# Transposing and scaling the next expert pair's rows ahead of the down projection of the pair before

## The chip, the cores and the metric

The kernel runs on one core of a Trainium2 chip. The metric is device time in microseconds; each profile below is of one execution. The engines are TensorE (PE; its weight loads are PEld), VectorE (DVE), ScalarE (ACT), GpSimd (POOL) and SyncE (SP). SP only issues DMAs here, and POOL issues the indirect ones.

## The reference, cut to what matters

Two decoder layers over 512 tokens of width 1024 in float32. Each layer is a mixer (attention) and then a mixture of 32 SwiGLU experts, of which each token uses two. The part that matters here, for one expert `e` of width 256:

```python
t = rmsnorm(h, ffn_norm)            # (512, 1024)
a = t @ w_gate[e]                   # (512, 256)
u = t @ w_up[e]
act = silu(a) * u * gates[:, e]     # zero for tokens not routed to e
y += act @ w_down[e]                # (512, 1024)
```

The output is the rows `h + y` of the last layer, normalised once more.

## The kernel before, in words

After the routing of a layer the kernel knows for each expert a list of up to 64 tokens (a further loop takes care of more). It works on pairs of experts: `NP = 16` pairs in a layer, 64 rows of each expert, so 128 rows of a pair stand on the 128 partitions. `p` is the pair, and "round p" is one turn of the loop over p in `experts`, which PE, ACT and DVE each run in their own instruction stream and which semaphores tie together.

The data of a pair goes this way:

1. POOL gathers its 128 rows of h (4 KB each) with an indirect DMA into one of three buffers `Xg[p % 3]` (L676, helper `gather`). The buffer of pair p is used again by pair p+3, so `expert_rows` on POOL waits for the end of `finish(p)` and then issues the gather of pair p+3, and right behind it the scatter of pair p.
2. `rows_to_columns(p)` on PE: waits for the gather (`s_g`), then 8 transposes of the rows into two PSUM banks (helper `transpose_rows`, L1039).
3. `columns_out(p)` on DVE: two multiplications by the gain, PSUM to the buffers `XT` (helper `rows_in`, L1757), each after its half of the transposes.
4. `gates(p)`, `ups(p)` on PE: 32 matmuls each (helper `product`, L1050). `gates(p)` waits for the weights and, by `s_xte`, for `columns_out(p)`.
5. ACT makes the silu (L1398), DVE multiplies it with the ups and the routing weight (`hidden`, L1752), PE transposes the result (`hidden_transposes`, L1056), ACT copies it out (L1401).
6. `finish(p)` on PE, one round later: the down projection, 16 matmuls of 512 columns (helper `down`, L1065), into banks 5 and 6. It waits by `s_ye` for DVE's `finish` of the pair before, which empties these banks.
7. `finish(lay, p)` on DVE: two instructions (L1776) take the down result plus, for rows that say so, the pair's own input rows out of PSUM into a single buffer `Y`. Ahead of them DVE waits until the scatter of the pair before has landed (`s_sc`), since it reads the same `Y`. For the last two pairs of a layer the result stays on the chip in buffers of its own, and no scatter follows.
8. POOL scatters `Y` by an indirect DMA to the tensor `expert_rows` in DRAM (L681).

Meanwhile SP loads the weights, two experts of 3 MB each per round, into buffers that come free as `s_gate`, `s_gu` and `s_y` rise (L452 gates and ups, L460 downs); eight gate/up slots and seven down slots are reached in advance. The pairs 12 to 15 of a layer use four of the gate/up slots only, so the loads of pairs 14 and 15 wait for the gates of pairs 12 and 13.

The order of the work in a round is written out by hand, one list for PE and one for DVE; nothing is reordered later.

Of the kernel before, what the change touches and what calls it, by code (L numbers as in the profile page):

```python
# [33 lines left out]
NP = NE // 2  # L34
# [57 lines left out]
def trunk(nc, x, attn_norm, ffn_norm, final_norm, e_w_in, e_b_f, e_w_out, o_w_in, o_q_norm, o_kv_norm,  # L92
# [87 lines left out]
    with ctx:  # L180
# [235 lines left out]
        def expert_slot(lay, e):  # L416

            w, d = SLOT_W[lay][slot_of(e)], SLOT_D[down_of(e)]
            name = ("expert", NE * lay + e)
            return GATE_UP[w], BUF[d], landed(w, name), landed(d, name)  # L420

        def ups_landed(lay, p):

            users = [q for q in range(NP) if slot_of(2 * q) == slot_of(2 * p)]
            return s_up[slot_of(2 * p) // 2], 32 * (len(users) * lay + users.index(p) + 1)
# [359 lines left out]
        def _(pe):  # L785
# [243 lines left out]
            def weights_to_slots(lay):  # L1029
                pe.wait_ge(s_wf, lay + 1)  # L1030
                for n in range(2 * C):
                    last = nc.tensor.matmul(bank[7][:, 160:224], rank_hot32[:, n, :],
                                            wfacts[:, n, :, :].rearrange("p q e -> p (q e)"),
                                            start=(n == 0), stop=(n == 2 * C - 1))
                last.then_inc(s_ws, 1)

            def transpose_rows(src, half):
                for k in range(4):
                    last = nc.tensor.transpose(bank[half][:, 128 * k:128 * k + 128],  # L1039
                                               src.rearrange("p (x k) -> p k x", k=KD)[:, 4 * half + k, :], ident)  # L1040
                return last

            def product(b, tiles, ready):

                for k in range(KD):
                    if k % 4 == 0:
                        ready(k // 4)
                    for a, w in enumerate(tiles):
                        at = slice(64 * a, 64 * a + 64)
                        last = nc.tensor.matmul(bank[b][at, 0:256], XT[k // 4][:, k % 4, at], w[:, 256 * k:256 * k + 256],  # L1050
                                                start=(k == 0), stop=(k == KD - 1))
                return last

            def hidden_transposes():
                for c in range(2):
                    last = nc.tensor.transpose(bank[4][:, 128 * c:128 * c + 128],  # L1056
                                               hid.rearrange("p (x c) -> p c x", c=2)[:, c, :], ident)
                return last

            def down(c, hT, tiles):  # L1060
                for half in range(2):
                    for a, d in enumerate(tiles):
                        at = slice(64 * a, 64 * a + 64)
                        col = DM * c + 512 * half
                        last = nc.tensor.matmul(bank[5 + half][at, :], hT[:, 128 * c + 64 * a:128 * c + 64 * a + 64],  # L1065
                                                d[:, col:col + 512], start=(c == 0), stop=(c == 1))
                return last
# [10 lines left out]
            def experts(lay):  # L1078
                base = NP * lay

                def rows_to_columns(p):
                    pe.wait_ge(s_g[p % 3], 16 * (GATHERS[p % 3] * lay + p // 3 + 1))
                    for half in range(2):
                        transpose_rows(Xg[p % 3], half).then_inc(s_xt, 1)

                def pair_slots(p):
                    return [expert_slot(lay, e) for e in (2 * p, 2 * p + 1)]

                def gates(p):
                    pair = pair_slots(p)  # L1090
                    for slot in pair:
                        pe.wait_ge(*slot[2])
                    product(2, [slot[0][0] for slot in pair], lambda half: pe.wait_ge(s_xte, 2 * (base + p) + half + 1))\
                        .then_inc(s_gate, 1)

                def ups(p):
                    pair = pair_slots(p)
                    pe.wait_ge(*ups_landed(lay, p))
                    product(3, [slot[0][1] for slot in pair], lambda half: None).then_inc(s_gu, 1)

                def downs_ready(p):
                    pe.wait_ge(s_hte, base + p + 1)
                    for slot in pair_slots(p):
                        pe.wait_ge(*slot[3])
                    if base + p:
                        pe.wait_ge(s_ye, base + p)

                def finish(p):
                    downs_ready(p)
                    tiles = [slot[1] for slot in pair_slots(p)]  # L1110
                    down(0, hT, tiles)
                    down(1, hT, tiles).then_inc(s_y, 1)

                rows_to_columns(0)
                for p in range(NP):
                    gates(p)
                    if p == 0:
                        weights_to_slots(lay)
                    ups(p)
                    if p:  # L1120
                        finish(p - 1)
                    if p + 1 < NP:
                        rows_to_columns(p + 1)
                    pe.wait_ge(s_hid, base + p + 1)
                    hidden_transposes().then_inc(s_ht, 1)

# [360 lines left out]
        def _(dve):  # L1487
# [3 lines left out]
            def then(ins):  # L1491

                order[0] += 1
                ins.then_inc(s_dv, 1)
                dve.wait_ge(s_dv, order[0])
# [207 lines left out]
            def spread_ranks(lay):  # L1703
                for k in range(2):
                    ins = nc.vector.tensor_tensor(rank_hot32[:, C * k:C * k + C, :],
                                                  cst[:, C_RANK:C_RANK + 128].unsqueeze(1).to_broadcast([128, C, 128]),
                                                  rpos[k].unsqueeze(2).to_broadcast([128, C, 128]), ALU.is_equal)
                ins.then_inc(s_wf, 1)
# [42 lines left out]
            def hidden(rows, weight, done):  # L1751
                nc.vector.scalar_tensor_tensor(hid[rows, :], bank[3][rows, 0:256], weight, sil[rows, :],  # L1752
                                               ALU.mult, ALU.mult).then_inc(done, 1)

            def rows_in(half, done):

                nc.vector.tensor_tensor(XT[half], bank[half][:, :].rearrange("p (k t) -> p k t", k=4),  # L1757
                                        rows_gain[:, 4 * half:4 * half + 4].unsqueeze(2).to_broadcast([128, 4, 128]),
                                        ALU.mult).then_inc(done, 1)
# [20 lines left out]
            def experts(lay):  # L1780
                base = NP * lay

                def columns_out(p):
                    for half in range(2):
                        dve.wait_ge(s_xt, 2 * (base + p) + half + 1)
                        rows_in(half, s_xte)

                columns_out(0)
                spread_ranks(lay)
                for p in range(NP):  # L1790
                    if p == 0:
                        dve.wait_ge(s_ws, 2 * lay + 2)
                        slot_weights(rtab, 192).then_inc(s_wt, 1)
                        then(slot_weights(wtab, 160))
                    dve.wait_ge(s_sil, base + p + 1)
                    dve.wait_ge(s_gu, base + p + 1)
                    hidden(slice(0, 128), wtab[:, p:p + 1], s_hid)
                    if p:
                        finish(lay, p - 1)
                    if p + 1 < NP:  # L1800
                        columns_out(p + 1)
                    if p == 1:
                        records(lay)
                    if 1 <= p <= 4:
                        list_further_tiles(lay, p - 1)
                    if p == 13:
                        dve.wait_ge(s_pos, 16 * (lay + 1))
                        for j in range(2):
                            ins = nc.vector.tensor_scalar(late_hot[:, j, :], token_row, late_tok[:, j:j + 1],
                                                          float(S // 2), ALU.subtract, ALU.is_equal)  # L1810
                        ins.then_inc(s_hot, 1)
# [176 lines left out]
```

## Time and profile before

| | us |
|---|---|
| median of 3 runs | 1120.27 (1119.33 to 1123.97) |
| the profiled execution, its own time | 1119.33 |
| its span, first to last instruction | 1117.3 |
| PE busy | 1023.6 (92%) |
| DVE busy | 379.6 (34%) |
| expert rounds of layer 0 (gates of pair 0 to down of pair 14) | 349 to 565 |
| expert rounds of layer 1 | 869 to 1084 |

The span leaves out 2.03 us of the execution's own time. Times in the profile count from the first instruction. In the chain of work that ended last each piece has its start, its length and its name; a DMA piece runs from the start of its issue to its landing.

### The profile page before, as it was taken

The numbers are of one execution on the slowest core, as the hardware profiler recorded it, in microseconds if no ns is written. First come the engines' busy times: TensorE is split into PE (matmuls) and PEld (weight loads), VectorE is DVE, ScalarE is ACT, GpSimd is POOL, SyncE is SP. The second block draws the span as 40 slices with busy tenths as digits, with TensorE's granted clock in tenths as the row PEclk, the third lists the DMA queues.
The fourth block names the chain that finished last, engine by engine and source line by source line (L and its number), as shares of the span: only waits on it lengthen the run. The fifth ranks groups of instructions, "written<-read, shape, count | busy, mean of one in ns | idle before, by whom it ended". The sixth has DMA issues, their size and how long they took to land.

```text
span 1117.3 us, 13016 instructions
## 1 busy us (share of the span) xinstructions
PE 1023.6 (92%) x5184; PEld 591.2 (53%) x5184; DVE 379.6 (34%) x1102; ACT 233.9 (21%) x605; POOL 90.6 (8%) x101
## 2 busy tenths in 40 slices
PE   5999999999998898989898998899999888889886
PEld 3344644455455565656544647536455655556552
DVE  3122721344155322222224216548136332222214
ACT  3121710244011000000012216537111100000012
POOL 2000000000001111111101000000101011111100
PEclk9999999999999999999999999999999999999999
DMA  9521107956228999999999220023634899999983
GB/s 328 220 89 60 76 2 201 229 211 226 100 76 321 418 420 419 420 420 388 368 349 310 76 75 1 10 76 152 232 132 171 318 421 420 419 420 420 416 331 154
DMA packets 63262, 276.41 MB, mean 247 GB/s; under 512 B 12635, under 2 KB 17227, under 8 KB 38619
## 3 DMA queue, kind: packets, MB, share of 16 engines
q1 hardware_dynamic: 53088, 256.95, 60.1%
q0 software_dynamic: 10112, 18.61, 4.8%
q8 instruction: 42, 0.69, 0.2%
q14 instruction: 20, 0.16, 0.0%
HBM read 261.94 MB, written 29.39 MB: 261 GB/s over the span
## 4 chain that ended last, share of the span: by engine, by line
PE 67%; DMA 18%; DVE 8%; issue 2%; ACT 2%; POOL 2%; DVEq 0%; POOLq 0%; ACTq 0%
DMA expert_rows<-K,small 17%; PE bank L837 13%; PE bank L927 10%; PE bank L1050 10%; PE bank L849 9%; PE bank L868 5%; PE bank L1065 4%; DVE K L1776 4%; PE bank L879 3%; PE bank L1073 3%; PE bank L895 2%; PE bank L1235 2%; POOL K L676 2%; PE bank L961 1%; ACT P L1361 1%
## 5 line engine op out<-in xcount | busy, mean ns | idle before, releaser
L837 PE MATMUL bank<-hnT,W 128*128 128x512 f32 x336 | 145.1, 593 | 0.8 <-ACT hnT L1327 0.8
L837 PEld LDWEIGHTS bank<-hnT,W 128*128 128x128 f32 x336 | 63.5, 190 | 80.5 <-issue 79.5
L1065 PE MATMUL bank<-D,PT 128*64 128x512 f32 x416 | 102.0, 593 | 2.3 <-DVE K L1776 2.3
L1050 PE MATMUL bank<-W,PT 128*64 128x256 f32 x640 | 80.1, 391 | 23.5 <-DVE PT L1757 23.5
L1752 DVE SCALAR_TENSOR_TENSOR PT<-bank,small,PT 128x256 f32<-128x256 f32 x32 | 15.5, 484 | 210.5 <-PE bank L1050 210.5
L1776 DVE SCALAR_TENSOR_TENSOR K<-K,small,bank 128x512 f32<-128x512 f32 x64 | 45.0, 745 | 116.2 <-DMA expert_rows<-K,small 69.8
L1050 PE MATMUL bank<-W,cst 128*64 128x256 f32 x640 | 77.9, 382 | 0.0
L868 PE MATMUL bank<-K,Q 128*128 128x256 f32 (+3 forms) x256 | 70.5, 417 | 6.1 <-ACT K L1346 3.4
L1050 PEld LDWEIGHTS bank<-W,PT 128*64 128x64 f32 x640 | 53.4, 139 | 39.8 <-issue 26.8
L849 PE MATMUL bank<-W,hnT 128*128 128x512 f32 (+2 forms) x256 | 71.4, 440 | 0.0
L1361 ACT ACTIVATE P<-P,nm 128x256 f32<-128x256 f32 (+3 forms) x128 | 68.2, 535 | 14.6 <-DVE nm L1544 14.1
L676 POOL DMA_INDIRECT K<-rows,small x32 | 32.8, 1025 | 450.2 <-DVE K L1776 300.4
L1050 PEld LDWEIGHTS bank<-W,cst 128*64 128x64 f32 x640 | 55.7, 139 | 14.9
L1401 ACT ACTIVATE PT<-bank 128x256 f32<-128x256 f32 x32 | 12.3, 384 | 238.4 <-PE bank L1056 238.4
L1065 PEld LDWEIGHTS bank<-D,PT 128*64 128x64 f32 x416 | 36.9, 137 | 45.3 <-issue 40.6
L927 PE MATMUL bank<-K,oT 128*128 128x512 f32 x128 | 58.7, 599 | 0.0
L849 PEld LDWEIGHTS bank<-W,hnT 128*128 128x128 f32 x256 | 40.4, 190 | 31.1 <-issue 31.1
L927 PE MATMUL bank<-Q,oT 128*128 128x512 f32 x128 | 55.4, 593 | 1.4 <-ACT oT L1377 1.4
L868 PEld LDWEIGHTS bank<-K,Q 128*128 128x128 f32 x256 | 40.6, 190 | 21.8 <-DVE nm L1544 6.3
L1544 DVE CUSTOM_DVE_ANT_0 P<-bank,cst 128x128 f32<-128x128 f32 (+1 forms) x96 | 46.1, 489 | 15.0 <-PE bank L868 13.8
L1398 ACT ACTIVATE PT<-bank,small 128x256 f32<-128x256 f32 x32 | 15.2, 474 | 156.0 <-PE bank L1050 154.0
L1039 PEld LDWEIGHTS bank<-cst,K 128*128 128x128 f32 x256 | 31.0, 193 | 26.2 <-issue 22.7
(245 smaller groups left out, 1430.1 us busy)
## 6 DMA issues: line engine op xcount, KB each, us to landing
D<-in_moe_w_down SPq DMA_DIRECT2D x48, 1024.0 KB, 16.8
W<-in_moe_w_gate SPq DMA_DIRECT2D x40, 1024.0 KB
W<-in_moe_w_up SPq DMA_DIRECT2D x40, 1024.0 KB
hnT<-in_moe_w_down SPq DMA_DIRECT2D x12, 1024.0 KB, 15.6
W<-in_e_w_in SPq DMA_DIRECT2D x5, 2048.0 KB
expert_rows<-K SPq DMA_DIRECT2D x2, 4096.0 KB, 34.5
V<-in_moe_w_gate SPq DMA_DIRECT2D x6, 1024.0 KB
Q<-in_moe_w_gate SPq DMA_DIRECT2D x6, 1024.0 KB
```

The source lines that it names most:

```text
L676: pool.indirect_dma_start(out=dst, out_offset=None, in_=h_dram[lay], in_offset=bass.IndirectOffsetOnAxis(ap=idx_col, axis=0), bounds_check ...
L837: last = nc.tensor.matmul(b[:, :], w[:, k, 128 * fb:128 * fb + 128], hnT[:, k, :], start=(k == 0), stop=(k == KD - 1))
L849: last = nc.tensor.matmul(b[:, at:at + width], hnT[:, k, 128 * c:128 * c + 128], w[:, k, c0:c0 + width], start=(k == 0), stop=(k == KD - 1))
L868: nc.tensor.matmul(bank[b % 3][:, 0:n], Q[:, u, 128 * i:128 * i + 128], K[:, kv, k0:k0 + n], start=True, stop=True).then_inc(s_qk, 1)
L879: last = nc.tensor.transpose(bank[pt_bank[j]][:, 128 * a:128 * a + 128], P[:, u % 2, at:at + 128], ident)
L927: last = nc.tensor.matmul(bank[g % 2][:, :], oT[:, c, k, :], w_out[half][:, k, :], start=(k == 0), stop=(k == KD - 1))
L1050: last = nc.tensor.matmul(bank[b][at, 0:256], XT[k // 4][:, k % 4, at], w[:, 256 * k:256 * k + 256], start=(k == 0), stop=(k == KD - 1))
L1065: last = nc.tensor.matmul(bank[5 + half][at, :], hT[:, 128 * c + 64 * a:128 * c + 64 * a + 64], d[:, col:col + 512], start=(c == 0), stop= ...
L1073: last = nc.tensor.matmul(bank[late_bank[c][half]][:, :], late_hot[:, p - LATE[0], 128 * c:128 * c + 128], late_y[p][:, 512 * half:512 * h ...
L1361: nc.scalar.activation(blk, blk, ACT.Exp, bias=nm[:, b % 8:b % 8 + 1], scale=-1.0, accum_out=den[:, b % 8:b % 8 + 1]).then_inc(s_exp, 1)
L1544: nc.vector.tensor_tensor_reduce(out=P[:, u % 2, p_col(f, i):p_col(f, i) + n], in0=bank[b % 3][:, 0:n], in1=cst[:, at + width - n:at + wid ...
L1776: ins = nc.vector.scalar_tensor_tensor(dst[:, at], Xg[p % 3][:, at], own[:, p:p + 1], bank[5 + half][:, :], ALU.mult, ALU.add)
```

## The change

In both lists the step for the next pair's rows moves up by one place. On PE, `rows_to_columns(p + 1)` stands ahead of `finish(p - 1)` and so right behind `ups(p)`. On DVE, `columns_out(p + 1)` stands ahead of `finish(lay, p - 1)` and so right behind `hidden`. Nothing is added or removed.

```diff
@@ PE, experts @@
                     ups(p)
+                    if p + 1 < NP:
+                        rows_to_columns(p + 1)
                     if p:
                         finish(p - 1)
-                    if p + 1 < NP:
-                        rows_to_columns(p + 1)
                     pe.wait_ge(s_hid, base + p + 1)
                     hidden_transposes().then_inc(s_ht, 1)
@@ DVE, experts @@
                     hidden(slice(0, 128), wtab[:, p:p + 1], s_hid)
+                    if p + 1 < NP:
+                        columns_out(p + 1)
                     if p:
                         finish(lay, p - 1)
-                    if p + 1 < NP:
-                        columns_out(p + 1)
                     if p == 1:
                         records(lay)
```

## Rows read from the trace of the kernel before

**Rows 1.** Page: TensorE's busy time, and the chain by line.
```profile
PE 1023.6 (92%) x5184; PEld 591.2 (53%) x5184; DVE 379.6 (34%) x1102; ACT 233.9 (21%) x605; POOL 90.6 (8%) x101
...
DMA expert_rows<-K,small 17%; PE bank L837 13%; PE bank L927 10%; PE bank L1050 10%; PE bank L849 9%; PE bank L868 5%; PE bank L1065 4%; DVE K L1776 4%; PE bank L879 3%; PE bank L1073 3%; PE bank L895 2%; PE bank L1235 2%; POOL K L676 2%; PE bank L961 1%; ACT P L1361 1%
```

**Rows 2.** Chain in order of time, round held by a scatter: start, us, what.
```profile
401.24 1.42 DVE K L1776 x2
...
402.92 1.02 POOL K L676
...
404.24 10.04 DMA expert_rows<-K,small
...
414.37 1.42 DVE K L1776 x2
```

**Rows 3.** Timeline of PE, round not held: start, us, op [idle before].
```profile
506.73 3.63 PE L1065 MATMUL bank<-D,PT 128*64 128x512 f32 x16
510.29 1.16 PE L1039 MATMUL bank<-cst,K 128*128 128x128 f32 x8
511.29 0.40 PE L1056 MATMUL bank<-cst,PT 128*128 128x128 f32 x2
512.57 1.95 PE L1050 MATMUL bank<-W,PT 128*64 128x256 f32 x16 [0.88 <-DVE PT L1757]
...
519.50 3.63 PE L1065 MATMUL bank<-D,PT 128*64 128x512 f32 x16
```

**Rows 4.** Timeline of DVE: finishes that open and close the rounds counted.
```profile
370.41 1.41 DVE L1776 SCALAR_TENSOR_TENSOR K<-K,small,bank 128x512 f32<-128x512 f32 x2 [2.87 <-PE bank L1065]
...
386.06 1.40 DVE L1776 SCALAR_TENSOR_TENSOR K<-K,small,bank 128x512 f32<-128x512 f32 x2 [5.75 <-DMA expert_rows<-K,small]
...
551.87 1.41 DVE L1776 SCALAR_TENSOR_TENSOR K<-K,small,bank 128x512 f32<-128x512 f32 x2 [2.88 <-PE bank L1065]
...
890.62 1.41 DVE L1776 SCALAR_TENSOR_TENSOR K<-K,small,bank 128x512 f32<-128x512 f32 x2 [2.87 <-PE bank L1065]
904.11 1.41 DVE L1776 SCALAR_TENSOR_TENSOR K<-K,small,bank 128x512 f32<-128x512 f32 x2 [3.58 <-DMA expert_rows<-K,small]
...
1071.36 1.41 DVE L1776 SCALAR_TENSOR_TENSOR K<-K,small,bank 128x512 f32<-128x512 f32 x2 [3.82 <-DMA expert_rows<-K,small]
```

**Rows 5.** Landings: L676 at 345, in 372:560, in 892:1062; L681 in 372:560.
```profile
DMA to landing us min/median/max: 4.2/4.2/4.2
...
DMA to landing us min/median/max: 7.9/8.0/9.5
...
DMA to landing us min/median/max: 7.7/8.1/9.3
...
DMA to landing us min/median/max: 6.1/10.1/11.8
```

**Rows 6.** Timeline of PE: first matmuls of gates after waits.
```profile
388.22 0.66 PE L1050 MATMUL bank<-V,PT 128*64 128x256 f32 x1 [3.77 <-DVE PT L1757]
...
920.58 1.95 PE L1050 MATMUL bank<-W,PT 128*64 128x256 f32 x16 [2.42 <-DVE PT L1757]
...
1058.14 3.11 PE L1050 MATMUL bank<-W,PT 128*64 128x256 f32 x16 [2.01 <-DVE PT L1757]
1073.52 1.95 PE L1050 MATMUL bank<-W,PT 128*64 128x256 f32 x16 [1.81 <-DVE PT L1757]
```

**Rows 7.** Chain in order of time: gates and ups of two rounds.
```profile
430.38 8.81 PE bank L1050 x64
...
499.80 7.13 PE bank L1050 x64
```

**Rows 8.** Windows: us, busy (x) of PE, PEld, DVE, ACT, POOL; PEclk, DMA, GB/s.
```profile
388.20:393.00 4.80, 4.78 (x24) 3.08 (x26) 1.35 (x4) 0.00 (x0) 2.00 (x2) 0.50 1.01 424
...
360.00:510.00 150.00, 134.59 (x980) 88.49 (x977) 36.32 (x74) 9.09 (x22) 20.69 (x20) 0.95 1.01 419
510.00:520.00 10.00, 9.12 (x80) 7.03 (x80) 2.80 (x5) 0.86 (x2) 2.65 (x3) 1.00 0.91 332
```

## The prediction

> **What bounds the kernel now.** I read the page first. PE is busy 92% of the span, but the largest single piece of the chain that ended last is not PE's: 17%, some 190 us, is the DMA that scatters expert rows [rows 1]. Next the chain in order of time, to see how a scatter gets on it [rows 2]: DVE's finish starts at 401.24, POOL starts the gather at 402.92 and the scatter at 404.24, the scatter lands at 414.28 and the next finish starts at 414.37. That is a closed loop of 13.13 us in which PE has no part: one buffer `Y`, one scatter in flight. In this kernel DVE's `columns_out` stands behind that finish, and the next `gates` behind `columns_out`, so PE is held too.
>
> Then the timeline of PE in a round that no scatter holds [rows 3]: down at 506.73, the row transposes at 510.29, the hidden transposes at 511.29 (0.40 long), 0.88 of waiting for DVE, gates at 512.57, the next down at 519.50. So gates and ups take 6.93, down 3.56, the row transposes 1.00, the whole round 12.77, of which PE works 11.9.
>
> Last, the timeline of DVE over a layer [rows 4]. From the second finish of a layer to its 14th there are 12 periods: 165.81 us in layer 0 (386.06 to 551.87) and 167.25 in layer 1 (904.11 to 1071.36), 13.9 each. The stage thus sits between PE's own 12.77 and a scatter loop of 13 to 14.
>
> **What the edit takes away.** No instruction is added or removed. Two waits leave the path to `gates`. The 0.88 goes: `columns_out(p+1)` now runs on DVE during `down(p-1)`, its cover being 3.5 us of PE work against two instructions of 0.68 each; with that cover gone it would cost the 0.88 again. And a late scatter no longer delays `columns_out`, only `finish` and the down after it. With nothing else late a round would be the 11.9 of PE's work, or the scatter loop if that is longer.
>
> **What it adds.** `rows_to_columns(p+1)` waits for the gather of pair p+1. POOL issues that gather when `finish(p-2)` is done, one round earlier; before, a `down` stood between that moment and the wait, now none does. Queued behind this wait on PE are `down(p-1)`, the hidden transposes and the next gates; for `down(p-1)` waits DVE's `finish(p-1)`, and for that POOL, with the gather of pair p+2 and the scatter of pair p-1. On DVE, `columns_out(p+1)` waits for the same transposes, and `finish(p-1)` behind it. So there is a new closed loop, finish, gather, transposes, down, finish:
>
> - start of finish to start of the gather's issue: 402.92 - 401.24 = 1.68 [rows 2]
> - issue to landing: the trace of before has 8 landings of this stage that can be read, with medians of 8.0 and 8.1, extremes 7.7 and 9.5 and a mean of 8.3 [rows 5]. I take 8.3. These gathers run at DMA engines that are full (419 GB/s); the one of the stage's start, in a lighter stretch, landed in 4.2.
> - landing to the waiting engine: 0.09, as the scatter's [rows 2]
> - transposes 1.00 and down 3.49 to the next finish (the end of the chain's down piece and its hand-over) [rows 3]
>
> The sum is 6.26 + 8.3 = 14.56 us, longer than PE's 11.9, than the scatter loop (the scatter lands about 3.2 us after its gather, while transposes and down take 4.5) and than the 13.9 of now. PE then idles 14.56 - 11.9 = 2.7 us a round, in one piece, ahead of the transposes.
>
> *A rule against it.* The trace says 7.7 to 9.5 us for a gather of 128 rows of 4 KB [rows 5]. The Trainium skill (DMA: Bandwidth & Descriptors, section on the anatomy of a DMA of the SWDGE path) gives 2.0 us plus the bytes over 436 GB/s; as an estimate from that page this is 3.2 us for 512 KB. The loop would be 9.5 us by it and hidden behind PE's work. The rows under load do not agree with it.
>
> **TensorE's clock.** A stretch after a wait can run at half clock: after the 3.77 us wait at 388.22 the granted clock was 0.50 (1.2 GHz) in 388.2 to 393 [rows 6, 8]. In the 26 waits ahead of gates after the first down I find nine of 1.93 us or more (the first at 388.22, the last at 1058.14); in seven of them the gates and ups then took longer, mostly 8.81 for 7.13, so 1.68 lost [rows 6, 7]; the one at 920.58 is one of the two that lost nothing. After the nine waits between 1.10 and 1.81 (the last and longest at 1073.52) nothing was lost [rows 6]. A wait of 2.7 is of the first kind. Its bounds are nothing and 1.68; what comes behind it now is transposes and down, 4.5 us of work inside the new loop. I take 0.8 x 1.68 = 1.35, since seven of nine fell and this wait is longer than most of them. The round becomes 15.9.
>
> **Where the new loop does not bind.** Over 360 to 510 the DMA engines are full; in 510 to 520 they move 332 GB/s, since all loads up to pair 13 are there and those of pair 14 await the gates of pair 12 [rows 8]. The same bytes go through, so this lull stays at about the same time, and a gather in it may take the 4.2 of a light stretch [rows 5], as one scatter landed in 6.1 [rows 5]. Then the loop is 6.26 + 4.2 = 10.5 and PE's 11.9 binds. I give two periods of each layer 12.3 (11.9 and something), the other ten 15.9: 183.6 us.
>
> **The sum,** against the profiled execution's 1119.33 us (span 1117.3 and 2.03 around it; the median of three, 1120.27, is 0.9 above it):
>
> - twelve periods: 183.6 - 165.81 = +17.8 in layer 0, 183.6 - 167.25 = +16.3 in layer 1
> - the way to the second finish. `down(0)` comes one set of transposes later (+1.0); then the first wait for a gather. In layer 0 the first finish goes from 370.41 to 371.4, and 1.68 + 8.3 + 0.09 + 1.00 + 3.49, with the clock's 1.68, put the second one at 387.7 instead of 386.06: +1.6. In layer 1 it is 891.6 and 907.9 instead of 904.11: +3.8 [rows 4]. Without the clock's part -0.1 and +2.1
> - the last full round, behind the 14th finish, has no row transposes and no 0.88 any more [rows 3]: -1.88, twice, -3.8
> - SP's loads that wait for a down are issued 1.0 us later against the ups. The queue is full then, so this costs nothing; with no backlog it costs at most that 1.0 for pair 14 and 15, covered by a lead of two rounds.
>
> 17.8 + 16.3 + 1.6 + 3.8 - 3.8 = +35.7, so 1155.0 us.
>
> **The rivals.**
>
> *A, forecast, 0.62: the gather loop binds and the clock mostly falls.* 1155.0; its own range is 1140 to 1170. The high end is the clock falling each time (16.24 a round: +6.8) and the lull not helping a gather (up to +14 for both layers), not both in full.
>
> *B, 0.18: the gather loop binds, the clock holds.* For it: two of the nine long waits lost nothing, and the matmuls ahead of the wait are now dense ones, not transposes. Ten periods of 14.56 and two of 12.3 are 170.2: +4.4 and +2.9; first rounds -0.1 and +2.1; less 3.8: +5.5, so 1125, with 1118 to 1136 around it (landings 0.4 to either side, 20 periods).
>
> *C, faster, 0.10: the gather is not late.* The step decides at a landing of 7.1 us: there the gather loop (6.26 + 7.1) equals a scatter loop of 13.35. Then only the scatter binds, and no longer PE through it: 24 periods of 13.35 for 13.88 are -12.7, the tails -3.8, so 1103. With landings as in the light stretch in each round PE's 11.9 would bind, near 1070. Against it stands that none of the eight landings was under 7.7, and that the engines stay full. The page's 3.2 us leads here.
>
> *D, no change, 0.06: the edit swaps one wait for an equal one.* The landings would be near 7.7, without a clock loss: 13.96 a round, 0.1 above now; 1118 to 1122.
>
> *E, 0.04: above 1170.* The waits for gathers grow as each late finish also makes the scatter late, which then shares the engines with the next gather.
>
> **How the numbers follow.** The time is A's. The range 1122 to 1170 leaves out C, most of D, E and a tail of B, together some 2 in 10. A difference of 0.5%, 5.6 us, is about what a measurement here tells from none. Faster: C and a little of D, 0.11. Same: most of D and the low end of B, 0.10. Slower: A, E and most of B, 0.79.
>
> **What would show it.** In the profile of the changed kernel: (1) PE waits ahead of L1039 on the DMA into K, some 2.5 to 3 us in about ten rounds of each layer, where before it was under 5 us in all; (2) ahead of L1050 no wait on DVE any more; (3) DVE's idle time ahead of L1776 is put down to PE and not to the scatter; the scatter leaves the chain and the gather enters it with some 20 x 8.3 us; (4) the finishes stand 15 to 16.5 us apart, and about 12 around 515; (5) the granted clock is at its lower level in transposes and down after these waits. I am wrong if gathers land in under 7 us, if the clock is not lost behind the new wait (then 1125), or if another wait, for weights, ends last.

## The result, and the profile after

The change made the kernel slower: 1176.49 us (median of 4 runs, 1173.72 to 1180.67) against 1121.05 for the kernel before beside it, a ratio of 1.0495 with a 95% interval of 1.0456 to 1.0534. The prediction was 1155 with a range of 1122 to 1170: the right side and the right mechanism, and 21 us short, outside the range.

The profiled execution took 1182.19 us (span 1180.2), more than any of the four timed ones; against the 1119.33 of the profile before that is +62.9 us, and the account below is made in these two.

The page of the kernel after: TensorE's busy time, DMA by slice, the chain by line.

```profile
PE 1056.1 (89%) x5184; PEld 565.5 (48%) x5184; DVE 383.7 (33%) x1102; ACT 233.8 (20%) x605; POOL 89.7 (8%) x101
...
DMA  9620009645459999687797110145327999976974
...
DMA K<-rows,small 17%; PE bank L837 12%; PE bank L1065 12%; PE bank L927 9%; PE bank L849 9%; PE bank L1050 6%; PE bank L868 5%; PE bank L1039 4%; DVE K L1776 3%; PE bank L1073 2%; PE bank L879 2%; PE bank L895 2%; PE bank L1235 2%; PE bank L961 1%; DVE P L1560 1%
```

The scatter is gone from the chain, and the gather stands there with the same 17% [rows 1]. PE has the same 5184 matmuls and is busy 32 us longer: they ran slower. The down projection's share (L1065) went from 4% to 12%.

The chain in order of time, one round of layer 0 (start, us, what), then one without a loss of clock, and then the two rounds of the lull:

```profile
474.20 1.42 DVE K L1776 x2
...
475.88 8.69 DMA K<-rows,small
...
484.61 1.76 PE bank L1039 x8
486.37 4.63 PE bank L1065 x16
...
491.02 1.42 DVE K L1776 x2
...
418.23 1.16 PE bank L1039 x8
419.39 3.61 PE bank L1065 x16
...
525.10 7.06 PE bank L1050 x64
532.16 1.08 PE bank L1039 x8
533.24 3.58 PE bank L1065 x16
536.83 0.43 PE bank L1056 x2
```

This is the loop: finish, gather, transposes, down, finish, 16.82 us here. Where [rows 2] had the scatter between two finishes, there is now the gather, and PE's transposes and down come on top of it. At 418.23 the same two PE pieces took 4.77 us instead of the 6.39 at 484.61. In the lull (525 to 549) the round is PE's alone, 7.06 + 1.08 + 3.58 + 0.43 = 12.15.

The waits (who waited for whom, us in total, times, longest), and the line L1776 (what ended DVE's idle time before it):

```profile
PE bank L1039 <- DMA K<-rows,small: 72.6, 23, 4.0
...
PE bank L1065: 122.2, 32
```

PE waited 72.6 us ahead of the transposes, 3.2 each in 23 waits (22 of them in the expert rounds, one for the first gather of layer 1); before, 1.4 in all. DVE's finish never waited for a scatter any more.

The timeline of DVE, the finishes that answer to [rows 4]:

```profile
390.91 1.41 DVE L1776 SCALAR_TENSOR_TENSOR K<-K,small,bank 128x512 f32<-128x512 f32 x2 [5.04 <-PE bank L1065]
...
583.05 1.41 DVE L1776 SCALAR_TENSOR_TENSOR K<-K,small,bank 128x512 f32<-128x512 f32 x2 [4.06 <-PE bank L1065]
...
943.95 1.41 DVE L1776 SCALAR_TENSOR_TENSOR K<-K,small,bank 128x512 f32<-128x512 f32 x2 [4.96 <-PE bank L1065]
...
1136.06 1.41 DVE L1776 SCALAR_TENSOR_TENSOR K<-K,small,bank 128x512 f32<-128x512 f32 x2 [4.00 <-PE bank L1065]
```

Twelve periods are 192.1 us in each layer, for 165.8 and 167.3 before: +26.3 and +24.9. Ten of them are 16.78 us in the mean and two 12.16.

Windows after two of the waits (us, busy of PE, PEld, DVE, ACT, POOL, PEclk, DMA share, GB/s):

```profile
383.00:388.00 5.00, 4.83 (x16) 2.57 (x18) 1.39 (x2) 0.00 (x0) 0.00 (x0) 0.50 1.03 430
418.00:423.00 5.00, 4.77 (x25) 2.12 (x26) 1.29 (x2) 0.00 (x0) 0.00 (x0) 1.00 1.01 425
484.50:489.50 5.00, 4.89 (x18) 2.41 (x20) 1.38 (x2) 0.00 (x0) 0.00 (x0) 0.66 0.01 4
```

After the wait of 3.99 us at 383 the granted clock was 0.50, the level of 1.2 GHz, for all five microseconds; after the 2.71 at 418 it stayed up; at 484.5, after a wait of 2.97, it was 0.66 in the mean, the lower level for about two thirds of the window.

### The profile page after: what moved, and what is told of

Read it like the earlier page. It is cut to its first block, busy times and chain, and to the rows that moved or that the text cites. A ratio compares the mean times of both kernels' runs of the same rounds, so it can differ in the third digit from the quotient of the medians.

```text
span 1180.2 us, 13016 instructions
## 1 busy us (share of the span) xinstructions
PE 1056.1 (89%) x5184; PEld 565.5 (48%) x5184; DVE 383.7 (33%) x1102; ACT 233.8 (20%) x605; POOL 89.7 (8%) x101
## 4 chain that ended last, share of the span: by engine, by line
PE 71%; DMA 18%; DVE 7%; ACT 2%; issue 2%; SPq 0%; DVEq 0%; ACTq 0%; POOLq 0%
DMA K<-rows,small 17%; PE bank L837 12%; PE bank L1065 12%; PE bank L927 9%; PE bank L849 9%; PE bank L1050 6%; PE bank L868 5%; PE bank L1039 4%; DVE K L1776 3%; PE bank L1073 2%; PE bank L879 2%; PE bank L895 2%; PE bank L1235 2%; PE bank L961 1%; DVE P L1560 1%
## 5 line engine op out<-in xcount | busy, mean ns | idle before, releaser
L1065 PE MATMUL bank<-D,PT 128*64 128x512 f32 x416 | 121.4, 688 | 2.3 <-DVE K L1776 2.3
L1039 PE MATMUL bank<-cst,K 128*128 128x128 f32 x256 | 46.9, 340 | 72.6 <-DMA K<-rows,small 72.6
L1776 DVE SCALAR_TENSOR_TENSOR K<-K,small,bank 128x512 f32<-128x512 f32 x64 | 45.0, 745 | 122.2 <-PE bank L1065 122.2
L1401 ACT ACTIVATE PT<-bank 128x256 f32<-128x256 f32 x32 | 12.3, 383 | 353.6 <-PE bank L1056 353.6
L1039 PEld LDWEIGHTS bank<-cst,K 128*128 128x128 f32 x256 | 37.6, 203 | 87.1 <-DMA K<-rows,small 84.5
L676 POOL DMA_INDIRECT K<-rows,small x32 | 32.8, 1026 | 513.6 <-DVE K L1776 362.5
L1361 ACT ACTIVATE P<-P,nm 128x256 f32<-128x256 f32 (+3 forms) x128 | 68.3, 535 | 14.6 <-DVE nm L1544 14.1
L1065 PEld LDWEIGHTS bank<-D,PT 128*64 128x64 f32 x416 | 34.2, 159 | 65.9 <-issue 61.7
L1050 PEld LDWEIGHTS bank<-W,cst 128*64 128x64 f32 x640 | 47.6, 138 | 22.0
L1050 PEld LDWEIGHTS bank<-W,PT 128*64 128x64 f32 x640 | 46.0, 138 | 23.1 <-issue 1.9
```

Source lines behind the costliest of these rows:

```text
L676: pool.indirect_dma_start(out=dst, out_offset=None, in_=h_dram[lay], in_offset=bass.IndirectOffsetOnAxis(ap=idx_col, axis=0), bounds_check ...
L1361: nc.scalar.activation(blk, blk, ACT.Exp, bias=nm[:, b % 8:b % 8 + 1], scale=-1.0, accum_out=den[:, b % 8:b % 8 + 1]).then_inc(s_exp, 1)
L1776: ins = nc.vector.scalar_tensor_tensor(dst[:, at], Xg[p % 3][:, at], own[:, p:p + 1], bank[5 + half][:, :], ALU.mult, ALU.add)
```

## The experiments

Each ratio is to the kernel before, run beside it on the same chip. Theory 1 is that the early wait for the gather closes a loop of finish, gather, transposes and down, and that TensorE's lower clock behind that wait makes the loop longer.

**The change on PE alone.** DVE keeps its old order, finish ahead of `columns_out`.

```diff
 # DVE, against the changed kernel
-                    if p + 1 < NP:
-                        columns_out(p + 1)
                     if p:
                         finish(lay, p - 1)
+                    if p + 1 < NP:
+                        columns_out(p + 1)
```

> Half of the change: PE's list as changed, DVE's list as before (finish(p-1) ahead of columns_out(p+1)). Theory 1 (the gather closes the loop, and the half clock behind its wait lengthens it): the gather loop is the same, but PE's idle time is now in two pieces, about 1.7 us ahead of the gates (behind finish and columns_out) and about 1.4 us ahead of the transposes. Both are too short for the clock to fall, so the round is 1.68 + 8.8 + 4.8 = 15.3 us instead of the 16.8 of the changed kernel, and the time is near 1146 us, less than with the whole change. Rival (the clock does not matter in this loop, only the landing): about 16.8 a round still and 1176 us. Rival 2 (the new order on DVE is what costs, since finish stands behind columns_out): the loss is gone, about 1120.

Measured: 1159.64 us, 1.0331 (1.0304 to 1.0359). Less than with the whole change, as theory 1 says and neither rival does, though 13 us above its number. The timeline of PE shows the idle time in two pieces, and the chain shows a round in which the clock fell even so:

```profile
423.42 1.95 PE L1050 MATMUL bank<-W,PT 128*64 128x256 f32 x16 [1.77 <-DVE PT L1757]
...
432.00 1.16 PE L1039 MATMUL bank<-cst,K 128*128 128x128 f32 x8 [1.45 <-DMA K<-rows,small]
...
468.16 8.81 PE bank L1050 x64
```

The ten long rounds are 15.2 us in the mean, the 15.3 expected. What the expectation left out is the 1.77 ahead of the gates: in the lull it makes a round 14.0 instead of 12.16, and the last full round 14.4 instead of 10.9 (there the gates and ups behind it also ran at the lower clock, 8.81 for 7.06), some 14 us in two layers.

**The change on DVE alone.** PE keeps its old order, down ahead of the row transposes.

```diff
 # PE, against the changed kernel
-                    if p + 1 < NP:
-                        rows_to_columns(p + 1)
                     if p:
                         finish(p - 1)
+                    if p + 1 < NP:
+                        rows_to_columns(p + 1)
```

> The other half: DVE's list as changed, PE's list as before. Theory 1: the wait for the gather stands behind the down as before, so no gather is late; a late scatter no longer holds columns_out and the gates. The stage goes by the scatter loop, about 13.35 us a round instead of 13.9, and PE waits in short pieces at the full clock: about 1107 us (1100 to 1113). Rival (finish, now 2.4 us behind the end of its down, makes scatter and next finish later by as much, so the round gets 13.35 + 1 or more): 1120 or above.

Measured: 1110.73 us, 0.9899 (0.9875 to 0.9922): faster than both kernels, some 12 us below the 1122.79 of the kernel before beside it. The chain of this kernel is the pure scatter loop:

```profile
428.08 1.42 DVE K L1776 x2
...
431.09 10.85 DMA expert_rows<-K,small
...
442.03 1.42 DVE K L1776 x2
```

Twelve periods of layer 0 take 161.5 us for the 165.8 of before, and the mean granted clock of the run is 0.992 for 0.981. PE does wait for gathers here too (36.1 us in 27 waits, none over 2.1), which the expectation ruled out, but these waits are not on the chain. So PE's half alone costs 37 us and DVE's alone gains 12, and the two do not add up: put on top of PE's half, DVE's costs 17 us more (1159.64 to 1176.49), since it gathers PE's idle time into one piece, behind which the clock falls.

**Filling PE's wait, with too much.** Matmuls whose results nobody uses, in 11 rounds of each layer in which the gather is late.

```diff
                     ups(p)
+                    if 2 <= p < NP - 1 and p not in (11, 12):
+                        for _ in range(6):
+                            nc.tensor.matmul(bank[0][:, 0:512], ident, cst[:, 0:512], start=True, stop=True)
                     if p + 1 < NP:
                         rows_to_columns(p + 1)
```

> The changed kernel with six matmuls of 512 columns of the identity into a free bank (2.6 us, results unused) ahead of the transposes of the next rows, in the rounds in which the gather is late (rounds 2 to 14 of each layer without 11 and 12). They stand in PE's wait for the gather. Theory 1: TensorE stays at its full clock, transposes and down take 4.8 us instead of 6.2, a round 15.3 instead of 16.8: about 1146 us. Rival (the lower clock does not lengthen the loop, or falls anyway): 1176 us.

Measured: 1184.95 us, 1.0561 (1.0535 to 1.0586), against both expectations. The chain says why:

```profile
427.24 7.06 PE bank L1050 x64
434.29 5.35 PE bank L1122 x12
439.64 0.88 PE bank L1039 x8
440.52 3.58 PE bank L1065 x16
```

Six matmuls were 12 instructions and 5.35 us, twice the wait they were to fill, so PE's own work set a round of 17.3. It is no test of the clock by its time; but transposes and down took 4.46 us, at full speed.

**Filling it with half as much.**

```diff
-                        for _ in range(6):
+                        for _ in range(3):
```

> As the run with filling matmuls before, but three of them instead of six: there each one was issued as two instructions of 0.44 us, so they took 5.35 us a round and became the bound themselves (17.3 us a round, 7.06 + 5.35 + 0.88 + 3.58 + 0.43). Three take 2.7 us, as long as the wait. Theory 1 (the lower clock behind the wait is part of the loop): transposes and down take 4.5 to 4.8 us instead of 6.2, a round 15.1 to 15.3 instead of 16.8, the way to the second finish is 3 us shorter: about 1144 us (1138 to 1150). Rival (the clock is no part of the loop): 1176.

Measured: 1139.37 us, 1.0175 (1.0147 to 1.0204). That is 37 us less than the changed kernel, for work that was added. A round in the chain:

```profile
432.60 1.42 DVE K L1779 x2
434.27 8.94 DMA K<-rows,small
443.25 1.16 PE bank L1039 x8
444.41 3.61 PE bank L1065 x16
448.04 1.42 DVE K L1779 x2
```

Transposes and down take 4.77 us instead of 6.39, and the mean clock of the run is 0.994 instead of 0.961. In the chain of the changed kernel the pieces that the lower clock lengthened add up to 36.5 us: 29 in the twenty long rounds, 5.8 in the way to the two second finishes, 1.7 in the gates at 901.15. So most of the 37 us are the clock's; the landings are also slightly shorter here (median of all gathers 8.2 for 8.4). The 18 us that remain over the kernel before are not the gather loop's alone: of the ten long rounds of layer 0 it closes four (15.4 to 15.8 us), and the other six (14.7 to 14.8) are PE's own work with the filling in it.

**The transposes between the halves of the down projection.**

```diff
 # PE, against the changed kernel
-                    if p + 1 < NP:
-                        rows_to_columns(p + 1)
-                    if p:
-                        finish(p - 1)
+                    if not p:
+                        rows_to_columns(1)
+                    else:
+                        downs_ready(p - 1)
+                        tiles = [slot[1] for slot in pair_slots(p - 1)]
+                        down(0, hT, tiles)
+                        if p + 1 < NP:
+                            rows_to_columns(p + 1)
+                        down(1, hT, tiles).then_inc(s_y, 1)
```

> PE transposes the next pair's rows between the two halves (c = 0 and c = 1) of the down projection instead of ahead of it; DVE as changed. Theory 1: the gather loop loses half a down, 1.68 + 8.8 + 1.2 + 1.8 = 13.5 us, as long as the scatter loop; PE waits only some 1.6 us, at the full clock: 13.6 a round and about 1105 us. If the clock falls even so, 15.2 a round and about 1135. Rival (the gather is not what closes the loop): near the 1176 of the changed kernel.

Measured: 1115.82 us, 0.9948 (0.9924 to 0.9972), 11 us above the number but on its side: 1.8 us of lead for the gather turn a loss of 5% into a small gain. PE still waited 0.9 to 1.9 us for the gather in the rounds from 420 to 455, and the scatter loop is on the chain again, with finishes 13.1 to 14.2 us apart.

**Shorter gathers, in both orders.** The gathers fetch 2 KB a row instead of 4 KB. The index then counts half rows, so what arrives are other rows' halves, and the second half of each expert row is stale: the computed values are not the reference's.

```diff
-out=dst, in_=h_dram[lay],
+out=dst[:, 0:512], in_=h_dram[lay].rearrange("s (f d) -> (s f) d", f=2),
```

> The changed kernel whose gathers of expert rows fetch 2 KB instead of 4 KB a row (the other half of each row buffer keeps what was there, so the computed values are not the reference's); instructions, waits and the scatters are the same. Theory 1 (the landing of the gather closes the loop): the landing falls to some 6 us, below the 7.1 at which the loop lets go, the clock stays up and the round is 12.3 to 12.8 us: about 1090 us (1082 to 1105), faster than the kernel before. Rival (the landing is mostly a fixed latency and not the transfer's own length): it stays near 8 and the time above 1150.

> The same halved gathers in the kernel before. Theory 1: the scatter, behind the gather in POOL's queue, lands some 2 us sooner, so its loop is about 11.5 us and PE's own 12.77 binds: 24 periods at 12.8 instead of 13.9, about 1094 us; then the change is worth about 0.6 to 0.9 us a round with short gathers, so the changed kernel with halved gathers is the faster of the two by 5 to 20 us, where with full gathers it is 55 us slower. Rival (the order costs something besides the gather): the changed kernel is slower here too.

Measured: 1116.74 us (0.9941, 0.9911 to 0.9970) in the changed order and 1106.97 (0.9867, 0.9834 to 0.9900) in the old. Both numbers missed, and so did the sign: the changed order is still the slower one, by 10 us instead of 55. Of the changed order these are the wait of PE, the row of all gathers, and a round of the chain:

```profile
PE bank L1040 <- DMA K<-rows,small: 37.3, 25, 2.6
...
DMA to landing us min/median/max: 3.1/6.7/8.3
...
416.44 6.93 DMA K<-rows,small
423.41 1.15 PE bank L1040 x8
424.57 3.61 PE bank L1066 x16
```

Half the bytes take off 1.7 us only (medians 8.4 and 6.7). The median is under the 7.1 at which the prediction said the loop lets go, and yet the loop still closes: its other pieces are 6.5 us (1.68, 4.77 and the hand-overs), so with a landing of 6.7 to 7.0 it is 13.2 to 13.5, and most finishes of layer 0 stand 13.1 to 13.6 apart. The 7.1 was the point at which the loop equals a scatter loop of 13.35; against PE's own 12.16 it lets go at 5.6 (an estimate from these pieces). In the old order most rounds are PE's 12.75, and near the end of layer 0 PE then waits for a load that lands at 551.1 and the next finish comes 19 us after the one before, which takes back part of that lead. So the pair does not speak for a cost of the order by itself: 45 of the 55 us went with the shorter landing, and the rest is again the gather loop.

**The gather behind the scatter.**

```diff
                     pool.wait_ge(s_ye, base + p + 1)
+                    scatter(lay, y_dram, Y, sidx[:, p:p + 1], s_sc)
                     if p + 3 < NP:
                         gather(lay, Xg[p % 3], gidx[:, p + 3:p + 4], s_g[p % 3])
-                    scatter(lay, y_dram, Y, sidx[:, p:p + 1], s_sc)
```

> The changed kernel with POOL's two DMAs of a round in the other order: the scatter of pair p first, the gather of pair p+3 behind it. Theory 1: the gather starts 1.3 us later and shares the engines with the scatter, so it lands 2 to 3 us later against the finish, and all of that is in the loop: 19 to 20 us a round, about 1230 us. Rival (the scatter's landing closes the loop, as before the change): a little faster than 1176.

Measured: 1240.96 us, 1.1075 (1.1019 to 1.1130), where theory 1 had about 1230. From the chain:

```profile
434.51 1.42 DVE K L1776 x2
436.19 1.01 POOL expert_rows L681
437.50 10.17 DMA K<-rows,small
447.72 1.97 PE bank L1039 x8
449.69 5.38 PE bank L1065 x16
455.09 1.42 DVE K L1776 x2
```

In this round the gather's issue is 1.3 us later, its landing 1.4 longer than the mean of the changed kernel, and the round is 20.6 us; outside the lull the rounds of layer 0 are 14.1 to 20.8. The scatter lands earlier and nobody is served by it.

**The gather one round earlier, in both orders.** POOL no longer waits for the finish that reads the buffer. For that, finish leaves out the rows' own part (the residual of the token) and copies the down result alone.

```diff
-                    pool.wait_ge(s_ye, base + p + 1)
                     if p + 3 < NP:
+                        pool.wait_ge(s_xt, 2 * (base + p) + 2)
                         gather(lay, Xg[p % 3], gidx[:, p + 3:p + 4], s_g[p % 3])
+                    pool.wait_ge(s_ye, base + p + 1)
...
-                    ins = nc.vector.scalar_tensor_tensor(dst[:, at], Xg[p % 3][:, at], own[:, p:p + 1], bank[5 + half][:, :],
-                                                         ALU.mult, ALU.add)
+                    ins = nc.vector.tensor_copy(dst[:, at], bank[5 + half][:, :])
```

> The changed order, but POOL issues the gather of pair p+3 as soon as the transposes of pair p are done, one round sooner; to free the buffer, finish copies the down result only and leaves out the rows' own part (the residual), so the values are not the reference's. Theory 1 (the change costs only because the wait for the gather now stands before the down that frees its buffer): no wait for gathers, TensorE at full clock, the round is PE's 12.2 us and the time 1080 us, or up to 1095 if the weights then come too late, since the DMA engines move 420 GB/s and the stage has little idle DMA time left. Rival (the new order costs something in itself): above the same kernel with the old order.

> The same early gathers and the same left-out residual in the order of before. Theory 1: the scatter no longer follows a gather in POOL's queue after each finish and lands sooner; PE's own 12.77 us binds: 24 periods at 12.8 for 13.9, about 1095 us, or up to 1103 with late weights. The changed order is then faster by 0 to 15 us, the opposite sign of the measured change. Rival: the changed order is slower here too.

Measured: 1114.54 us (0.9938, 0.9916 to 0.9959) in the changed order, 1117.23 (0.9951, 0.9928 to 0.9974) in the old; their runs overlap (1112.34 to 1117.90 and 1113.97 to 1120.35), so the two orders can't be told apart by their times. The change's cost is gone, as theory 1 says, and of the rival's slower order nothing is seen. The timeline of DVE in the old order tells the two apart by the round:

```profile
383.75 1.29 DVE L1777 COPY K<-bank 128x512 f32<-128x512 f32 x2 [2.84 <-PE bank L1066]
396.39 1.29 DVE L1777 COPY K<-bank 128x512 f32<-128x512 f32 x2 [2.84 <-PE bank L1066]
```

Up to the first late weights its finishes stand 12.63 us apart, those of the changed order 12.16: without the gather in the loop the new order is the faster one by 0.47 a round. Neither kernel reached the number given, and the chain of the changed order says what ends last instead:

```profile
385.17 7.06 PE bank L1051 x64
392.23 1.08 PE bank L1040 x8
393.31 3.58 PE bank L1066 x16
396.90 0.43 PE bank L1057 x2
...
450.99 31.71 DMA hnT<-in_moe_w_down
482.95 5.94 PE bank L1066 x16
```

For eight rounds, 372.6 to 469.9, a finish comes every 12.16 us, PE's own round, as in the lull of the changed kernel. Then PE has outrun the weights: a load issued at 451 lands at 482.7, the next finish comes 19 us after the one before, and the last full round of the layer ends at 563.3, where it ended at 564.6 in the kernel before. Over 350 to 563 the DMA engines move 412 GB/s there, for 397 over 349 to 565 in the kernel before. The old order runs into late loads too, and its last full round ends at 563.3 as well.

## Why the prediction missed

**What held.** That the early transposes wait for the gather, that this closes a loop through the next finish, that the scatter leaves the path, and that the clock falls behind the wait: (1) 3.2 us of wait in 23 waits where 2.5 to 3 in about 20 were forecast; (2) 1.2 us of waits ahead of the gates; (3) DVE's finish waits for PE alone; (4) two short rounds a layer, 12.16 for the 12.3, at 525 to 549 instead of about 515; (5) the lower clock in transposes and down. The last full round is 1.83 us shorter, for the 1.88 given. Keeping the clock up with filling work alone took 37 us off, so its place in the sum is shown.

**What failed is the size of the loop, in the step that adds it up.** The ten long rounds are 16.78 us for 15.9. By the pieces of layer 0's chain:

| piece of a long round | predicted | measured | over 20 rounds |
|---|---|---|---|
| issue to landing | 8.3 | 8.77 (mean of ten, 8.01 to 9.38) | +9.4 |
| transposes and down at full clock, behind a wait | 4.49 | 4.77 | +5.6 |
| lost to the clock | 1.35 | 1.44 (nine of ten rounds) | +1.8 |
| the rest (finish, hand-overs) | 1.77 | 1.79 | +0.4 |

The largest term is the landing. It was taken as the mean of eight gathers of the kernel before, all into one of the three buffers. The traces also hold the sixteen marks that each gather leaves as it lands, of the other buffers too; counted to the last mark, the gathers that belong to the twenty long rounds took 8.49 us in the kernel before and 8.75 in the changed one. So some 0.2 us of the miss came from the choice of the eight. The other 0.26 lies between two single profiles in which the landings of one kernel differ by up to 1.8 us, so whether the change itself made them longer stays open. The second was an error of reading: I took 1.00 and 3.49 from a round in which PE flowed from down to transposes [rows 3]; behind a wait the same instructions need 1.16 and 3.61.

**Three single places had too little.** The way to the second finish cost +4.9 us in layer 0, where +1.6 was given: the wait was 3.99 us, POOL issued this first gather some 0.8 us later than in the other rounds, and transposes and down took 7.71, a loss of 2.9 instead of the 1.68 that I carried over from the gates. The row for a larger loss was there: behind the wait of 3.77 us, the longest of the kernel before, gates and ups had taken 9.55, a loss of 2.4 and not 1.68:

```profile
388.22 9.55 PE bank L1050 x64
```

In layer 1 it was, from the first gates on, +8.0 for +3.8; there the first gates (901.15) ran at the lower clock too. And 2.5 us lie between the layers, where the first gather of layer 1 landed 7.29 us after its issue for the 5.14 of before and ended a wait of 3.53 for 1.38; no run was aimed at that.

The sum by profile: 26.3 + 24.9 + 4.9 + 8.0 - 3.7 + 2.5 = 62.9, all of the difference. Against the forecast 35.7 the twelve-period terms are 17 us short, the first rounds 7.5, the piece between the layers 2.5.

**The range.** Its high end, 1170, held the clock falling each time and part of the lull lost, but no landing longer than the mean of eight, all of which were one buffer's gathers. A mean landing of 9 us, inside their 7.7 to 9.5, would alone have added 14.

**The rule that spoke for a hidden gather.** By the rows of layer 0 the gathers of the long rounds landed in 8.0 to 9.4 us, beside DMA engines that were full for most of that time, and in 3.6 and 5.4 in the lull (issues at 526.4 and 538.6; the engines moved 2 GB/s in 530 to 535). The estimate of 3.2 us from the Trainium skill (DMA: Bandwidth & Descriptors, the anatomy of a DMA of the SWDGE path) is near the 3.6, whose engines were nearly idle, and well under half of those in the long rounds. There the measurement decides against it.

**The clock.** Filled waits kept the mean granted clock of the run at 0.994, empty ones of the same length brought it to 0.961. The Trainium skill (TensorE: Matmul & The Clock Gate, Part 1) describes the lower level as the default state that activity releases; by that rule the two runs differ as they should.

## What to carry to other kernels

Before a wait is moved up, find who frees what it waits for: if the work that it is moved past feeds that release, the wait becomes part of a loop, and the loop's length, not the engine's busy time, is the new round. Cost such a loop with durations taken behind a wait, not from a flowing round, and count the lower clock in the TensorE work behind the wait: here that work ran slower behind 21 of the 23 waits of 2.5 to 4 us. And take the two halves of a change apart: here the half on VectorE alone is 1% faster than before, while the whole change is 5% slower, and it is also slower than TensorE's half alone.

## What the runs showed of the hardware

A gather of 128 rows of 4 KB landed 8.0 to 9.4 us after its issue beside the stream of weight loads (median of all 8.4), and in 3.6 with the engines nearly idle; with half the bytes the median was 6.7. By these two sizes some 3.4 of the 8.4 us go with the bytes (an estimate: twice the 1.7 between them) and the larger part does not.

The loss of clock behind one wait was 1.6 us in nine of the ten long rounds of each layer and 2.9 behind the wait ahead of each layer's second finish (3.99 and 3.42 us). Two waits of 2.70 and 2.71 us (988.25 and 418.23) lost nothing, while others of 2.50, 2.65 and 2.70 (1053.72, 518.29, 971.62) lost their 1.6 or 1.7: the length of a wait alone does not decide. A float32 matmul written once in the code stands in the profile as two instructions: six with 512 columns were 12 of 0.44 us each, as the eight of a down are 16.

One queue issues all weight loads in order, so a load that must wait for a down holds those behind it. In SyncE's timeline of the changed kernel the loads of two downs stand for 16.78 us, and the gates' come right behind them:

```profile
474.57 16.78 SPq L460 DMA_DIRECT2D D<-in_moe_w_down  x2
491.39 0.94 SPq L452 DMA_DIRECT2D W<-in_moe_w_gate  x2
```

The DMA engines stood at 4 GB/s from 484.5 to 489.5, in the middle of the expert rounds, though no wait for weights followed from it.
